# Fetching the latent-attention weights with the fifth input chunk, and leaving one turn of the weight ring empty

**Trace summary.** The page is one execution under the profiler, slowest core; times in us unless marked ns, Lnnn a source line. Parts: engine busy times, 40 slices in busy tenths (PEclk is TensorE's granted clock), DMA queues, the critical chain, the costliest instruction groups (busy, mean ns, idle before and its releaser), DMA issues.

```text
span 2459.5 us, 38882 instructions
## 1 busy us (share of the span) xinstructions
PE 2372.5 (96%) x14368; PEld 2066.1 (84%) x14368; DVE 1938.8 (79%) x3972; ACT 547.2 (22%) x962; POOL 298.0 (12%) x228
## 2 busy tenths in 40 slices
PE   8898999999999999999999998999999999999998
PEld 7766998669897899999999877698978999999997
DVE  6336787769998888888888775399988888888887
ACT  3433332222233200000000146222332000000001
POOL 0000000026680000000000000266800000000000
PEclk9999999999999999999999999999999999999999
DMA  6414788863315555555555551233154555555553
GB/s 237 181 51 181 263 319 321 332 266 126 95 44 164 174 185 185 186 185 185 187 188 187 197 205 43 90 125 95 44 170 162 185 186 186 187 188 188 188 188 129
DMA packets 97875, 430.08 MB, mean 175 GB/s; under 512 B 11248, under 2 KB 11888, under 8 KB 90864
## 3 DMA queue, kind: packets, MB, share of 16 engines
q1 hardware_dynamic: 97776, 428.75, 48.8%
HBM read 427.66 MB, written 1.05 MB: 174 GB/s over the span
## 4 chain that ended last, share of the span: by engine, by line
PE 83%; DVE 13%; ACT 2%; DMA 1%; issue 1%; SPq 0%; DVEq 0%; ACTq 0%; PEldq 0%
PE ps L503 66%; PE ps L548 5%; PE ps L772 4%; DVE HN L1785 4%; DVE HN L1783 3%; PE ps L561 3%; PE ps L598 1%; DMA ring<-in_stream 1%; PE ps L619 1%; DVE arena L1795 1%; PE ps L698 1%; PE ps L734 1%; DVE ring_rounded L1373 1%; DVE ring_rounded L1803 1%; ACT arena L1011 1%
## 5 line engine op out<-in xcount | busy, mean ns | idle before, releaser
L503 PE MATMUL ps<-ring_rounded,HN_rounded 128*128 128x512 f32 (+1 forms) x3104 | 751.0, 391 | 9.0 <-DVE ring_rounded L1803 5.4
L503 PEld LDWEIGHTS ps<-ring_rounded,HN_rounded 128*128 128x128 f32 x3104 | 566.7, 188 | 127.6 <-issue 16.0
L503 PE MATMUL ps<-ring_rounded 128*128 128x256 f32 x3264 | 619.4, 283 | 0.0
L1803 DVE TENSOR_TENSOR ring_rounded<-ring,ring_rounded 128x1024 fp32r<-128x1024 f32 x460 | 561.7, 1222 | 19.5 <-ACT ring_rounded L1205 12.4
L503 PEld LDWEIGHTS ps<-ring_rounded 128*128 128x128 f32 x3264 | 522.3, 191 | 7.9
L503 PE MATMUL ps<-HT_rounded,ring_rounded 128*128 128x256 f32 x1632 | 461.8, 283 | 0.0
L1799 DVE CAST ring_rounded<-ring 128x1024 fp32r<-128x1024 f32 x406 | 280.0, 690 | 154.2 <-DMA ring<-in_experts_u 152.9
L503 PEld LDWEIGHTS ps<-HT_rounded,ring_rounded 128*128 128x128 f32 x1632 | 312.5, 191 | 7.9
L1215 ACT ACTIVATE HN<-ps 128x256 f32<-128x256 f32 x204 | 78.5, 385 | 1061.8 <-PE ps L503 1061.8
L503 PE MATMUL ps<-parts 128*128 128x256 f32 (+2 forms) x1184 | 250.7, 302 | 7.7 <-DVE ring_rounded L1373 5.9
L503 PEld LDWEIGHTS ps<-parts 128*128 128x128 f32 x1184 | 193.8, 190 | 18.1 <-issue 7.8
(11 more groups left out here) (254 smaller groups left out, 2535.3 us busy)
## 6 DMA issues: line engine op xcount, KB each, us to landing
ring<-in_experts_u SPq DMA_DIRECT2D x256, 512.0 KB, 4.2
ring<-in_experts_v SPq DMA_DIRECT2D x256, 512.0 KB, 3.5
ring<-in_stream SPq DMA_DIRECT2D x45, 2048.0 KB, 8.9
arena<-in_ada SPq DMA_DIRECT2D x96, 512.0 KB, 7.3
ring<-in_stream SPq DMA_DIRECT2D x2, 1024.0 KB, 6.1
arena<-in_keys SPq DMA_DIRECT2D x2, 1024.0 KB, 13.7
ring<-in_stream SPq DMA_DIRECT2D x1, 1664.0 KB, 8.2
ring<-in_stream SPq DMA_DIRECT2D x1, 1040.0 KB, 19.3
```

What stands on the lines that cost most here:

```text
L503: mm = pe.matmul(out_, p, q, start=(first and i == 0), stop=(last and i == 2))
L1803: return dve.tensor_tensor(dst, src, h.bitcast(F32), ALU.subtract)
```

**Old kernel.**

| what | before |
|---|---|
| time, median of 3 runs | 2463.57 us (2462.3 to 2465.15) |
| the profiled execution: its time, its span | 2461.26 us, 2459.5 us |
| TensorE matmul busy | 2372.5 us (96%) |
| VectorE busy | 1938.8 us (79%) |
| ScalarE busy | 547.2 us (22%) |
| granted TensorE clock, mean | 0.988 |
| HBM traffic | 174 GB/s over the span |

**Reference program.**

```python
def first_block(x, mem, ...):
    h = rmsnorm(x, norm_mix)
    c_q, c_kv, k_rope, fq, fk, fv, f_logit, cq, ck, cv = split(h @ w_in)      # w_in: 1024 x 1956
    q  = rmsnorm(c_q, q_norm) @ w_uq                                           # 256 x 384
    kv = rmsnorm(c_kv, kv_norm) @ w_ukv                                        # 128 x 768
    # rotary on parts of q and k, latent attention; a forgetting attention; a chunked one with a relative bias
    x = x + rmsnorm(concat(...)) @ w_o
    # cross-attention over mem: keys and values are rmsnorm(mem, norm_mem) @ w_ckv   # 1024 x 1024
    ...                                                                        # gated feed-forward network
# second_block: modulated layers, a gating layer, a differential attention, and twice a product-key expert layer
```

**Modification.** The latent weights (384 x 2 + 768 floats in each partition) are put behind the fifth input chunk in its slot and come with its transfer, which grows from 2048 to 3584 floats in each partition. Their own turn in the ring goes. The cross keys and values each move up one turn, and the turn after them is "empty": no transfer, its semaphore is counted up by SyncE, so that all chunks from the output projection on keep their slots. The high and low parts of the fifth chunk still cover only its first 2048 floats (IN_PARTS_SIZE). In ScalarE's list the high part of the cross values moves behind the stores of the latent products. In VectorE's list the low part of the cross keys moves ahead of the bias adds and the forget gate's start, and that of the cross values behind the rotation.

```diff
--- before.py
+++ after.py
@@ -79,7 +79,7 @@
 
 
 def _plan():
-    order = [("win", i) for i in range(5)] + [("mla",), ("ck",), ("cv",), ("wo", 0), ("wo", 1), ("wcq",), ("wco",)]
+    order = [("win", i) for i in range(5)] + [("ck",), ("cv",), ("empty",), ("wo", 0), ("wo", 1), ("wcq",), ("wco",)]
     order += [("gu", i) for i in range(FT // 2)] + [("down", i) for i in range(6)]
     order += [("ev", 0), ("ev", 1), ("ev", 2), ("evs",), ("evo", 0), ("evo", 1)] + [("pq", 0, i) for i in range(4)]
     order += [("od", i) for i in range(6)] + [("odo", 0), ("odo", 1)] + [("pq", 1, i) for i in range(4)]
@@ -100,8 +100,10 @@
 BLOCKS_A = 59
 BUFFER = [b % 3 if b < BLOCKS_A else (b - BLOCKS_A) % 7 for b in range(ADA_BLOCKS)]
 assert sum(BLOCKS_BEHIND.values()) == ADA_BLOCKS
-SIZE = {("mla",): 2 * 384 + 768, ("evs",): 1024, ("down", 5): 2048}
+SIZE = {("empty",): 0, ("evs",): 1024, ("down", 5): 2048}
 SIZE |= {("win", i): KT * (WIN[i + 1] - WIN[i]) for i in range(5)}
+IN_PARTS_SIZE = {name: SIZE.get(name, SLOT) for name in IN_PARTS}
+SIZE[("win", 4)] += 2 * 384 + 768
 
 
 def gate_steps(g):
@@ -425,11 +427,11 @@
 
         def weights_low(name):
             s = chunk_no[name] % SLOTS
-            return ring_r[:, s * SLOT:s * SLOT + SIZE.get(name, SLOT)]
+            return ring_r[:, s * SLOT:s * SLOT + IN_PARTS_SIZE.get(name, SLOT)]
 
         def weights_high(name):
             buffers = start_high if name in START_PARTS else w_high
-            return buffers[:, split_no[name] % 2, 0:SIZE.get(name, SLOT)]
+            return buffers[:, split_no[name] % 2, 0:IN_PARTS_SIZE[name]]
 
         def wait_weights(eng, name):
 
@@ -657,15 +659,14 @@
                     turn("lat", 3)
                 if i == 2:
                     turn("mem")
-            wait_weights(pe, ("mla",))
-            w = weights(("mla",))
-            rows(("mla",), "mq", lat_t, r3(w[:, 0:768], 2), 384, 2, norm="lat")
+            w = weights(("win", 4))[:, IN_PARTS_SIZE[("win", 4)]:]
+            rows(("win", 4), "mq", lat_t, r3(w[:, 0:768], 2), 384, 2, norm="lat")
             for half in range(2):
                 for b in range(NB):
                     t = claim(("mkv", half, b))
                     mm = pe.matmul(t[:, 0:384], lat_t[:, 2, b * P:(b + 1) * P], w[:, 768 + half * 384:768 + (half + 1) * 384],
                                    start=True, stop=True)
-                    released[("mla",)] = publish(mm, ("mkv", half, b))
+                    released[("win", 4)] = publish(mm, ("mkv", half, b))
             pe.wait_ge(sem("ht_parts"), HT_PARTS["mem"])
             turned_in_parts(("ck",), None, mem_parts, "ck")
             pe.wait_ge(sem("roped"), 1)
@@ -1001,7 +1002,7 @@
                 if n >= 2:
                     s, v = released[IN_PARTS[n - 2]]
                     act.wait_ge(s, v)
-                act.activation(weights_high(name), weights(name), ACT.Copy).then_inc(sem("weights_high"), 1)
+                act.activation(weights_high(name), weights(name)[:, 0:IN_PARTS_SIZE[name]], ACT.Copy).then_inc(sem("weights_high"), 1)
 
             def soft(u):
 
@@ -1053,13 +1054,13 @@
             for b in range(NB):
                 put(pe_[:, b, :], (("win", 4), b), src=lambda t: t[:, 0:256])
             stored("win")
-            high_part(("cv",))
             for b in range(NB):
                 put(mq[:, b, :], ("mq", b), src=lambda t: t[:, 0:384])
             for half in range(2):
                 for b in range(NB):
                     put(mkv[:, b, half * 384:(half + 1) * 384], ("mkv", half, b), src=lambda t: t[:, 0:384])
             stored("mla")
+            high_part(("cv",))
             for i in range(2):
                 put(cross_k[:, 2 * i:2 * i + 2].rearrange("p a t -> p (a t)"), ("ck", i))
             act.wait_ge(sem("forget_in"), 1)
@@ -1370,7 +1371,7 @@
             def low_part(name):
 
                 dve.wait_ge(sem("weights_high"), split_no[name] + 1)
-                dve.tensor_tensor(weights_low(name), weights(name), weights_high(name).bitcast(F32), ALU.subtract).then_inc(sem("weights_low"), 1)
+                dve.tensor_tensor(weights_low(name), weights(name)[:, 0:IN_PARTS_SIZE[name]], weights_high(name).bitcast(F32), ALU.subtract).then_inc(sem("weights_low"), 1)
 
             def wait_own_tile(name):
                 i = tile_no[name]
@@ -1515,6 +1516,7 @@
             gain("mem", mem_t, col("norm_mem"))
             low_part(("win", 4))
             split_ht(mem_t, mem_parts)
+            low_part(("ck",))
             dve.wait_ge(sem("masks"), 64)
             for h in range(4):
                 step(dve.tensor_tensor(relb[:, :, h, :], relb[:, :, h, :], chunked, ALU.add))
@@ -1527,9 +1529,6 @@
             step(dve.tensor_tensor(fz[:, 1], fz[:, 0], fz[:, 2], ALU.min))
             settle()
             dve.sem_inc(sem("forget_in"), 1)
-            low_part(("ck",))
-            low_part(("cv",))
-
             dve.wait_ge(sem("stored"), STORED["mla"])
             for b in range(NB):
                 q = mq[:, b, :].rearrange("p (h n) -> p h n", h=4)
@@ -1547,6 +1546,7 @@
                     step(dve.tensor_copy(k[:, h, 64:96], k[:, 0, 64:96]))
             settle()
             dve.sem_inc(sem("roped"), 1)
+            low_part(("cv",))
             dve.wait_ge(sem("forget_ln"), 1)
             step(dve.scalar_tensor_tensor(out=fz[:, 1], in0=fz[:, 0], scalar=0.0, in1=fz[:, 3], op0=ALU.min, op1=ALU.subtract))
             settle()
@@ -2149,6 +2149,10 @@
                 if i >= SLOTS:
                     s, v = released[STREAM[i - SLOTS]]
                     sp.wait_ge(s, v)
+                if name == ("empty",):
+                    released[name] = released[STREAM[i - SLOTS]]
+                    sp.sem_inc(sem(f"arrived{i % SLOTS}"), 16)
+                    return
                 sp.dma_start(weights(name), d["stream"][i, :, 0:SIZE.get(name, SLOT)]).then_inc(sem(f"arrived{i % SLOTS}"), 16)
 
             def load_experts(l):
@@ -2298,8 +2302,10 @@
         c = slice(512 * j, 512 * j + 512)
         if kind == "win":
             t = _tiles(w_in[:, WIN[j]:WIN[j + 1]])
-        elif kind == "mla":
-            t = np.concatenate([_tiles(m["w_uq"][0]), _tiles(m["w_ukv"][0])], 1)
+            if j == 4:
+                t = np.concatenate([t, _tiles(m["w_uq"][0]), _tiles(m["w_ukv"][0])], 1)
+        elif kind == "empty":
+            continue
         elif kind == "ck":
             t = _tiles(ckv[:, 0:512])
         elif kind == "cv":
```

**Outcome.** About level: a run takes 0.31% less time than it did.

The kernel took 2453.86 us (median of 7 runs, 2448.68 to 2454.95). The kernel before, timed beside it, has a median of 2460.18 us over its seven runs (2457.84 to 2465.15). The ratio is 0.9969, 95% interval 0.996 to 0.9978: about 7.6 us faster (0.0031 x 2460), between 5.4 and 9.8; the two medians are 6.3 us apart. The three runs of before that stood ahead of the prediction (median 2463.57) lay high: the 31 runs of the same kernel that were later taken beside the experiments have a median of 2460.25 us.

A forecast was written before the change was run, and what follows sets the result against it. The prediction took a serial hand-off (fetch, ScalarE rounding, VectorE completion before the first cross product) as the bound. Idle 5.9 plus slow matmuls 2.1 gave 8.0 us off the path, hence 2455.6 us, range 2453 to 2459.5.

The forecast's parts named there:

- forecast mechanism: Before the cross keys' product: taking the latent weights' turn out of the ring lets their chunk be fetched earlier, 8.0 us gained.
- the idle stretch: TensorE's 5.91 us idle ahead of the cross keys' product goes; the product starts at 67 instead of 72.97 us, 5.9 us earlier.
- the slow matmuls: The cross keys' product, 13.64 us against an equal one's 11.54, loses its half-rate first matmuls, about 2.1 us.
- The guarding steps: Keys' rounding 56.8 to 60.5 us, low part done at 65; values' rounding 67 to 71, low part ready near 77.5.
- The landing of the keys' weights: The first cross chunk, fetched after the third turn in the ring, arrives near 52 us.
- The feared loss: Larger fifth transfer delays the fifth product, second cross chunk's later low part stalls TensorE: 2466 us; chance of slower 0.03.
- the rest, from the attention on, moves up unchanged: All work from the first attention to the end shifts earlier unchanged, so the 8.0 us on the path reach the total.

**Why the forecast mechanism held and the rest of the kernel did not stay as it was.**

**The main cause: one ring turn that held up a fetch.** In the kernel before, the weights of the cross keys could be fetched only when TensorE had finished the fourth input chunk, at 56.22 us. Transfer, high part and low part then stood in line, TensorE had nothing to do from about 67 to 72.97 us, and the product after it ran its first 3 us at a granted clock of 0.50. The change lets the weights be fetched a chunk earlier; they are there just after 49 us. The keys' product starts at 66.97 us and takes 11.30 us instead of 13.64, and the first attention starts at 91.12 us instead of 99.54. With this fetch alone held back again, the attention started at 99.36 us and the kernel took 2459.66 us, 1.0005 of the kernel before (0.9994 to 1.0017).

**The sum of the forecast.** It was 5.9 us for the idle stretch and 2.1 us for the slow matmuls, 8.0 us at the attention. The trace shows 6.00 (72.97 to 66.97), 2.34 (13.64 to 11.30) and 0.09 in the values' product (11.19 to 11.10), 8.42 us in all but for rounding. Of the 6.00, 5.91 are the idle stretch and 0.09 a lead that was there before it. The second term, 2.1 us, was mis-sized: it was read against an equal product of 11.54 us, and without the idle stretch this one took 11.30. That this term belongs to the clock was shown by filling the idle stretch of the kernel before with throwaway matmuls: the same product took 11.31 us. With the fetch held back and neither a transfer nor a low part beside the product's first 3 us, it took 13.61 us at a clock of 0.50. The Trainium skill, TensorE: Matmul & The Clock Gate, Part 1: The HAM clock gate, says that TensorE's clock has two levels, 1.2 and 2.4 GHz, chosen by how busy it has been of late; the trace agrees, with a granted clock of 0.50 and about half the rate behind the idle stretch.

**The guarding steps.** The forecast said that ScalarE's high part of the keys would run at 56.8 to 60.5 us (measured 56.6 to 60.3), VectorE's low part end at 65 (64.7), the values' high part run from 67 to 71 (67.7 to 71.3) and their low part end near 77.5 (77.2). All came within 0.7 us. (The rotation's 4.8 us are 4.7 by the rows it was read from.) The landing of the keys' weights, put near 52 us, came about 3 us sooner, which changes nothing, since ScalarE was waiting for its buffer until 56.2. The forecast calls the chunk whose product ends at 56.22 us the third; it is the fourth, and the third is the one that the fetch follows after the change. The reordered lists are what keeps the last part of the gain. With the old lists on the new ring TensorE waited 1.7 us for the rotated heads and the attention started at 92.90 us; with the new lists on the old ring it started at 99.83 us and the kernel took 1.0003 of the time of before.

**The feared loss.** The strongest way to a slower kernel was that the larger fifth transfer would delay the fifth product and that the values' low part would stall TensorE. ScalarE did wait 1.13 us for that transfer, with the fifth product still 12 us away, and the low part was ready 2.8 us early. Neither reached TensorE.

**The step that failed** is "the rest, from the attention on, moves up unchanged", by which the 8.0 us of the start was taken off the whole time, and with it the level of 2463.57 us from which it was taken. The level first: the three runs behind it lay 3.3 us above the 31 runs taken later. Against those, the medians differ by 6.4 us and not by 8.0. The forecast of 2455.6 us is thus 1.7 us above the measured median of 2453.86 by two misses that partly cancel, a level 3.3 us too high and a gain 1.6 us too large; that it came so near is in part luck. By the ratio the gain is 7.6 us, with 8.0 inside its interval. The range, 2453 to 2459.5 us, was drawn without the spread of the kernel after, whose seven runs lie between 2448.68 and 2454.95 us, two of them below the range.

Then the rest of the kernel. How far the profiled run of after is ahead of that of before, by the starts of the same work in the two chains of waits:

| work | before, us | after, us | ahead by, us |
|---|---|---|---|
| first attention | 99.54 | 91.12 | 8.42 |
| output projection | 152.89 | 145.19 | 7.70 |
| first gated feed-forward product | 244.08 | 234.73 | 9.35 |
| first product of the second block | 444.18 | 434.82 | 9.36 |
| the product behind it | 460.93 | 450.66 | 10.27 |
| end of the span | 2459.5 | 2448.3 | 11.2 |

The work between these points is the same, and the lead still falls and rises. The following places show by what. Between attention and output projection, the transposes of the normed rows (chain of waits of after):

```profile
141.39 1.92 PE ps L582 x8
...
143.41 1.78 PE ps L582 x8
145.19 27.48 PE ps L550 x64
```

and the same kernel in stretches:

```profile
137.00:141.00 4.00, 2.19 (x20) 2.00 (x18) 1.68 (x10) 3.60 (x15) 0.00 (x0) 1.00 0.00 0
141.00:145.00 4.00, 3.52 (x16) 3.15 (x17) 3.79 (x14) 0.29 (x2) 0.00 (x0) 0.57 0.02 4
```

In the kernel before the chain of waits has these transposes as

```profile
151.82 1.06 PE ps L580 x8
```

with a clock of 1.00 from 149.5 to 153 us; in after the clock is 0.57 and 8 of them take 1.78 to 1.92. The second place is in the cross-attention: eight transposes behind its softmax, and its last product. The chains of waits of before and of after:

```profile
211.43 1.94 PE ps L609 x8
...
220.42 15.71 PE ps L698 x32
```

```profile
203.74 1.07 PE ps L611 x8
```

and around the last product, which in after is not in the chain, stretches of 17 us that answer to each other, in before and then in after:

```profile
220.00:237.00 17.00, 16.58 (x42) 7.76 (x43) 12.46 (x18) 5.38 (x5) 0.00 (x0) 0.90 0.43 155
```

```profile
211.00:228.00 17.00, 15.56 (x46) 7.58 (x47) 12.56 (x18) 5.79 (x6) 0.00 (x0) 1.00 0.55 174
```

Here before had the lower clock, 0.72 from 209 to 213 us and 0.58 from 221 to 225, where after had 1.00. From these transposes to the start of the last product (211.60 in after) the lead grows from 7.69 to 8.82 us. The product itself takes 15.7 us in before and 14.0 in after, but only 0.5 us of that reach the lead, since in after the next work waits for VectorE and not for TensorE. The third place is the first product of the second block, the same 64 instructions in the chains of three kernels, before, after, and the one with the new ring and the old lists:

```profile
444.18 16.76 PE ps L561 x64
```

```profile
434.82 15.84 PE ps L563 x64
```

```profile
434.72 14.05 PE ps L563 x64
```

Between 444 and 448 us the granted clock of before is 0.50; in after it is 0.52 for the first 4 us and then 1.00; in the third kernel it is 1.00 throughout. That kernel, 1.8 us behind after at the attention, had caught up before this place: the transposes of the normed rows took it 1.06 us, and the query product of the cross-attention 14.07 us, where before and after both took 15.75 (clock 1.00 over its first 4 us, 0.57 in the other two). So its profiled span, 2447.6 us, is 0.7 us below that of after. The slow stretches follow short idle times of TensorE, and whether the clock drops there differs from kernel to kernel though the idle time is the same: 2.20 and 2.21 us ahead of the first place in before and after, 1.45 and 1.01 us in both ahead of the transposes and the product of the second. The single runs fit this: those of the third kernel with a mean clock of 0.992 or 0.993 took 2449.34 to 2451.49 us, those with 0.987 took 2461.18 and 2461.56. So the profiled pair's 11.2 us is 8.4 us at the attention and 2.8 us behind it, of which the places above show 1.9 us and 0.9 us was not followed further. Part of the 2.8 us belongs to the profiled run of before and not to the change: the kernel with the fetch held back and the one with the new lists alone reach the attention within 0.3 us of before, and yet their profiled spans, 2457.9 and 2457.6 us, show 1.4 and 2.2 us gained behind it. Whether moving the later work earlier made the drops in after fewer on average, or whether they fell so by chance in this pair, is not shown: the median gain by the ratio, 7.6 us with 5.4 to 9.8, fits the 8.4 us without it. How much of the 8.4 us at the attention arrives at the end on average stays open within that interval.

**What to carry to other kernels.**

In a ring of weight slots, look at which product releases the slot of the next chunk that TensorE will wait for. Here a small chunk that took a whole turn between large ones made the next fetch wait for one product more, and putting it in the unused rest of a neighbouring slot advanced the following chunks by a turn, at the price of a longer transfer for which ScalarE waited 1.13 us and TensorE not at all. Then put the lists of the helping engines into the order in which TensorE will now ask for their results, or part of the gain is handed back; and count an idle stretch of TensorE at more than its length, because the product behind it may start at half clock (here 5.9 us of idle cost 2.3 us more).

**What the runs showed of the hardware that was not expected.**

The granted clock can drop after a short idle time: 2.0 us of idle ahead of the fillers was followed by a clock of 0.68 over the next 4 us, and 46 filler instructions took 7.0 us where 5.6 were worked out from the trace. A wait of 1.7 us at 78 to 80 us in another kernel was followed by no visible drop (clock 1.00 from 78 to 88 us), though its 16 transposes took 1.95 us instead of 1.75. The Trainium skill, TensorE: Matmul & The Clock Gate, Part 1: The HAM clock gate, says that the number of slow matmuls at the start of a kernel varies from run to run. Here it was so in the middle as well: the same 64 instructions took 14.05, 15.84, 16.76 and 17.10 us in four kernels that do not differ in that part. That is why a difference of 2 us in a kernel of 2460 us is read at a landmark of the trace rather than from the total time.
